# Hybrid encoder with grouped experts: the last tile's results in a buffer of their own, the others read back while it runs

## The chip, the cores and the metric

One core of a Trainium2 chip runs the whole kernel in one launch. The metric is the device time of that core in microseconds, as the median of three runs. SP and POOL below are the engines SyncE and GpSimd, PE is TensorE, ACT is ScalarE, DVE is VectorE. An entry such as "SPq" in a row is the engine's queue issuing a DMA.

## The reference

Two groups of 256 tokens (512 in all, 1024 wide, float32) go through two encoder layers with shared weights and a last norm. A layer is a modulated norm, two parallel attentions with gates, an output projection, and then a mixture of 16 experts of which each token takes two:

```python
for e in range(N_EXPERTS):
    a = jax.nn.silu(t @ w_gate[e]) * (t @ w_up[e])
    out = out + gate[:, e:e + 1] * (a @ w_down[e])
...
x = x + gate2 * grouped_moe(h2, w_router, router_bias, w_gate, w_up, w_down)
```

`gate` is zero but for the token's two experts, where it holds the normalized router scores. After the second layer comes `rms_norm(x, final_norm)`, and both groups are outputs.

## The kernel before

**Stages.** In each layer PE first forms four of the twelve blocks of the modulation (`ada_rows`, `ada_cols`, L811 and L830), then the projections, eight periods of attention with one further modulation block in most of them (L1019 to L1036), the merge, the output projection and the router. Every large product is computed as three products of split operands (high and low parts), which is why ACT makes a high part and DVE a low part of each weight slice before PE may use it.

**The experts.** DVE sorts the 1024 choices (512 tokens times two) by expert into tiles of at most 128 rows. A tile is one expert's: POOL gathers its rows from `rows_by_token`, PE, ACT and DVE compute gate, up and down, ACT copies the result to `y_row` (L1627), and POOL scatters its rows by the number of the choice to the DRAM buffer `y_by_choice` (1024 x 1024, `scatter`, L2450). Tiles run in pairs, and in this data there are 16 in each layer. The last one, number 1 of the last pair (`ends_here`), has its two down parts as its last work on PE.

**The read-back.** SP reads all of `y_by_choice` back into SBUF in four DMAs of 1 MB, one for each 128 tokens with both choices (`load_rows_back`, L675 to L682). It waits until both scatters of the last pair have landed (`y_stored`). Then ACT multiplies the first choice by its weight `gw[:, 0]` (`weigh_first` L1318, and L1679 at the end), DVE adds the second choice times `gw[:, 1]` (`combine` L1851, `gated_sum` L2389), and PE transposes the sum (L868) or adds it to the residual (L1234).

**Queues.** A DMA queue serves in order. SP's queue (q1 in the rows) carries all weights, and between the layers it stands as: modulation blocks 0 to 3, the four read-backs, then block `qa`, `kva`, `qb` and so on of the projections. `qa` is thus behind the read-back. Each block of weights has one of six ring slots of 2 MB, and SP issues it when PE has freed the slot (`used`). POOL's DMAs go to another queue (q0). In the attention of a layer SP loads modulation blocks 5 to 11 two to three periods ahead of PE's `ada_rows` of them, which PE runs between the attention's matmuls, in order.

**SBUF.** `zone` is used again and again: the read-back goes to its columns 0 to 8191, where the experts have two of their buffers of high parts (0 to 4095), the gathered rows and their split halves. `y_row` lies at 10240 to 12287.

**Order between the layers.** PE, ACT and POOL report to DVE (`arrived`), which clears the semaphores and lets them go on (L1866 to L1872). POOL reports before its last scatter. DVE then waits for `ada_cols` 0 to 3 (`ada_sum`), does the four sums of `combine`, the low part of weight group 0 (`low_part(0)`, which needs ACT's high part and so `qa`), and only then `add_gated` for the eight column blocks (L1847), from which the next norm follows.

## Time and profile before

| | us |
|---|---|
| median of 3 runs | 1549.5 |
| lowest, highest | 1547.37, 1552.57 |
| the profiled execution | 1550.57 |
| its span in the trace | 1548.7 |
| PE busy in the span | 1432.5 |
| DVE, ACT, POOL busy | 1006.8, 865.1, 122.4 |

PE is busy for 92% of the span, so what matters are the places where it stands still, and what ends each of these waits. The span is 1.9 us shorter than the device time of the same execution. Rows give a start in us from the span's start, a duration, the engine, the line, the operation, and in brackets how long the engine was idle before and what released it.

### The profile page before, as it was taken

What the parts mean: (1) busy time and instruction counts of PE and PEld (TensorE: products, weight loads), DVE (VectorE), ACT (ScalarE), POOL (GpSimd) and SP (SyncE); (2) the same over time, 40 slices, a digit from 0 to 9 for tenths busy, and PEclk for the clock granted to TensorE, in tenths of its full rate; (3) what the DMA queues carried; (4) which work ended last, traced back from release to release, by engine and by line L of the source; (5) the groups of instructions that cost most, each with busy time, mean ns of one, the idle gap of its engine ahead of it and who ended that gap; (6) DMA issues with size and microseconds to landing.
All of it is one profiled execution on the core that took longest, in us unless ns stands there. A gap on an engine that the chain in (4) does not pass through costs nothing. (4 is left out here: it accounts for less than half of the span.)

```text
span 1548.7 us, 19269 instructions
## 1 busy us (share of the span) xinstructions
PE 1432.5 (92%) x6810; PEld 1088.1 (70%) x6810; DVE 1006.8 (65%) x1256; ACT 865.1 (56%) x1232; POOL 122.4 (8%) x143
## 2 busy tenths in 40 slices
PE   5799989999889999999859999899997999999997
PEld 2677558887667777777537765688774877777775
DVE  1565685325388888888363929733255888888874
ACT  4632595323257777777354228822225577777764
POOL 1000000000021111122000000000000121111110
PEclk8899999999999999999969999999998999999998
DMA  9622761113359999999763138211145599999944
GB/s 325 233 101 104 271 219 55 55 55 109 127 187 353 364 374 357 363 354 361 263 220 109 55 118 321 106 55 55 57 161 194 204 368 369 364 367 361 360 177 167
DMA packets 148368, 341.49 MB, mean 220 GB/s; under 512 B 8351, under 2 KB 10545, under 8 KB 148176
## 3 DMA queue, kind: packets, MB, share of 16 engines
q1 hardware_dynamic: 136880, 317.20, 56.3%
q0 software_dynamic: 10704, 22.57, 4.1%
q10 hardware_dynamic: 720, 0.87, 0.2%
q8 instruction: 39, 0.64, 0.2%
q14 instruction: 25, 0.20, 0.0%
HBM read 333.08 MB, written 24.12 MB: 231 GB/s over the span
## 5 line engine op out<-in xcount | busy, mean ns | idle before, releaser
L778 PE MATMUL bank<-x_hi,w_lo 128*128 128x512 f32 x608 | 244.1, 402 | 19.7 <-DVE w_lo L1770 7.3
L779 PE MATMUL bank<-x_lo,w_hi 128*128 128x512 f32 x608 | 238.8, 393 | 0.0
L780 PE MATMUL bank<-x_hi,w_hi 128*128 128x512 f32 x608 | 238.8, 393 | 0.0
L2278 DVE TENSOR_TENSOR w_lo<-ring,x_lo 128x2048 fp32r<-128x2048 f32 x92 | 210.4, 2289 | 29.0 <-ACT x_lo L1586 28.6
L1586 ACT CAST zone_r<-ring 128x2048 fp32r<-128x2048 f32 x92 | 176.0, 1913 | 28.5 <-PE bank L1155 16.1
L1586 ACT CAST x_lo<-ring 128x2048 fp32r<-128x2048 f32 x92 | 176.1, 1918 | 26.3 <-PE bank L1170 14.6
L1153 PE MATMUL bank<-w_lo,zone_r 128*128 128x512 f32 x384 | 156.0, 406 | 0.0
L1770 DVE TENSOR_TENSOR w_lo<-ring,w_hi 128x1024 fp32r<-128x1024 f32 x84 | 102.2, 1221 | 81.6 <-ACT w_hi L1316 80.9
L778 PEld LDWEIGHTS bank<-x_hi,w_lo 128*128 128x128 f32 x608 | 115.3, 190 | 51.6 <-issue 23.0
L779 PEld LDWEIGHTS bank<-x_lo,w_hi 128*128 128x128 f32 x608 | 115.3, 190 | 26.3 <-issue 2.4
L780 PEld LDWEIGHTS bank<-x_hi,w_hi 128*128 128x128 f32 x608 | 115.1, 189 | 24.6
L1316 ACT CAST w_hi<-ring 128x1024 fp32r<-128x1024 f32 x84 | 87.3, 1046 | 26.7 <-PE bank L780 13.1
L1155 PE MATMUL bank<-zone_r 128*128 128x512 f32 x256 | 101.3, 396 | 0.0
L1154 PE MATMUL bank<-zone_r 128*128 128x512 f32 x256 | 100.9, 394 | 0.0
L1521 ACT ACTIVATE zone<-bank 128x512 f32<-128x512 f32 x32 | 19.1, 598 | 136.1 <-PE bank L780 136.0
L1154 PE MATMUL bank<-x_lo,zone_r 128*128 128x512 f32 x240 | 95.1, 396 | 0.0
L1155 PE MATMUL bank<-x_lo,zone_r 128*128 128x512 f32 x240 | 95.0, 396 | 0.0
L2278 DVE TENSOR_TENSOR w_lo<-ring,zone_r 128x2048 fp32r<-128x2048 f32 x32 | 73.4, 2292 | 21.7 <-ACT zone_r L1586 21.4
L1153 PEld LDWEIGHTS bank<-w_lo,zone_r 128*128 128x128 f32 x384 | 72.3, 188 | 15.5 <-issue 0.2
L2278 DVE TENSOR_TENSOR w_hi<-ring,zone_r 128x2048 fp32r<-128x2048 f32 x32 | 73.4, 2292 | 6.2 <-ACT zone_r L1586 6.0
L2443 POOL DMA_DIRECT2D rows_by_token<-zone x8 | 4.4, 548 | 826.6 <-ACT zone L1569 825.8
L2446 POOL DMA_INDIRECT zone<-rows_by_token,row_now x28 | 53.7, 1917 | 201.3 <-DMA y_by_choice<-zone,row_now 196.1
(316 smaller groups left out, 2766.4 us busy)
## 6 DMA issues: line engine op xcount, KB each, us to landing
ring<-in_w_gate SPq DMA_DIRECT2D x32, 2048.0 KB, 13.7
ring<-in_w_up SPq DMA_DIRECT2D x32, 2048.0 KB, 14.9
ring<-in_w_down SPq DMA_DIRECT2D x32, 2048.0 KB, 9.7
ring<-in_w_ada SPq DMA_DIRECT2D x24, 2048.0 KB, 13.5
ring<-in_w_in SPq DMA_DIRECT2D x16, 2048.0 KB, 7.9
ring<-in_w_out SPq DMA_DIRECT2D x4, 2048.0 KB, 7.7
zone<-y_by_choice SPq DMA_DIRECT2D x8, 1024.0 KB, 8.0
ring<-in_w_branch_a SPq DMA_DIRECT2D x2, 2048.0 KB, 8.3
```

The costliest lines, as they stand in the source:

```text
L778: mm(out, lo, x_first, start=start, stop=False)
L779: mm(out, hi, x_second, start=False, stop=False)
L780: return mm(out, hi, x_first, start=False, stop=stop)
L1153: mm(out, xg_hi[:, par, c, :], wv[:, c, :], start=(c == 0), stop=False)
L1154: mm(out, xg_lo[:, par, c, :], hi[:, k, :], start=False, stop=False)
L1155: ins = mm(out, xg_hi[:, par, c, :], hi[:, k, :], start=False, stop=(c == KC - 1))
L1316: nc.scalar.copy(w_hi[:, n % W_BUFS, :, :], group_view(ring[SLOT[b]], b, c)).then_inc(S["w_hi_ready"], 1)
L1521: af(gates[:, n % 2, :], ps[:, :], ACT.Sigmoid).then_inc(S["gate_ready"], 1)
L1586: nc.scalar.copy(part_hi[buf], ring[EXPERT_SLOTS[par][k]][:, h * 2048:(h + 1) * 2048])\
L1770: v.tensor_tensor(group_view(w_lo[SLOT[b]], b, c), group_view(ring[SLOT[b]], b, c), w_hi[:, n % W_BUFS, :, :].bitcast(F32), ALU.subtract). ...
L2278: v.tensor_tensor(w_low[EXPERT_SLOTS[par][k]][:, cols], ring[EXPERT_SLOTS[par][k]][:, cols], part_hi[buf].bitcast(F32), ALU.subtract)\
L2446: pool.indirect_dma_start(xg[:, par, :], None, h2_dram, bass.IndirectOffsetOnAxis(ap=index, axis=0), bounds_check=TOK - 1, oob_is_err=Fals ...
```

## The change

- There is a second DRAM buffer for each layer, `y_of_last_tile` (512 x 1024), with one row for each token. The last tile of the layer is scattered there, by token, and no longer to `y_by_choice`.
- `load_rows_back` now waits for the last tile's up parts on PE (`part_used`), for the scatter of the tile before it, and for the one before that, but not for the last tile's scatter. A new `load_last_back` waits for the last scatter and reads the new buffer in four DMAs of 512 KB into `got_last` (columns 8192 to 12287 of `zone`). Both stand at the same place of SP's queue, ahead of `qa`.
- `mask_last` computes, on DVE and ahead of each layer's expert loop, which choices are in the last tile, moves their weights from `gw` to `gw_last` and leaves zeros in `gw`. It has eight operations on 128 x 1 to 128 x 8 elements, all but one of which are waited for.
- The sum becomes two: first both choices with the masked weights (`first_sum`, `choices_sum`), then `got_last` times `gw_last` (`last_sum`, `gated_sum`). That is four more operations on 128 x 1024 elements at each end of the experts. Between the layers ACT and DVE do the first sums between the copies and sums of the modulation blocks.
- At the end ACT weighs all four row blocks ahead of its first `tok_rms`, and DVE does all four `choices_sum` ahead of the first `gated_sum`.
- Rows that no tile of a layer writes are still read and multiplied by a zero weight, so POOL fills `y_by_choice` and both new buffers with zeros, once, in layer 0: 16 DMAs of 512 KB from DRAM (1024 columns of zeros are added to the constants) to DRAM, issued when the fifth `v_ready` is there, which is when the projections are done and the attention begins. POOL waits for them all before it writes `rows_by_token`.
- One `memset` of 16 elements on DVE goes.

```diff
+        y_last = [nc.dram_tensor(f"y_of_last_tile{l}", (TOK, D), F32, kind="Internal").ap() for l in range(DEPTH)]
...
+            def load_last_back(pairs, layer):
+                sp.wait_ge(y_stored[1], pairs * 16 + 16)
+                nc.sync.sem_inc(sp_passed, 1)
+                for t in range(TT):
+                    sp.dma_start(got_last[:, t, :], y_last[layer - 1][t * P:(t + 1) * P, :]).then_inc(last_rows[t], 16)
+
             def load_rows_back(pairs, layer):
-                for par in range(2):
-                    sp.wait_ge(y_stored[par], pairs * 16 + 16)
+                sp.wait_ge(part_used, pairs * 12 + PARTS_BEFORE - 2)
+                sp.wait_ge(y_stored[0], pairs * 16 + 16)
+                sp.wait_ge(y_stored[1], pairs * 16)
                 nc.sync.sem_inc(sp_passed, 1)
                 for t in range(TT):
                     sp.dma_start(got_both[:, :, t, :],
...
                     if b == "qa" and layer:
                         load_rows_back(before, layer)
+                        load_last_back(before, layer)
...
-            def weigh_first(layer):
-
-                for t in range(TT):
-                    act.wait_ge(got_rows[t], layer * 16)
-                    af(got[0][:, t, :], got[0][:, t, :], ACT.Identity, scale=gw[:, 0, t:t + 1])\
-                        .then_inc(S["got_weighed"], 1)
+            def weigh_first(layer, t):
+
+                act.wait_ge(got_rows[t], layer * 16)
+                af(got[0][:, t, :], got[0][:, t, :], ACT.Identity, scale=gw[:, 0, t:t + 1])\
+                    .then_inc(S["got_weighed"], 1)
...
                     for i in range(ADA_FIRST):
+                        weigh_first(layer, i)
                         ada_copy(i)
-                    weigh_first(layer)
...
-                if t >= 2:
-                    tok_rms(t - 2)
-            for t in range(TT - 2, TT):
+            for t in range(TT):
...
+            def first_sum(own, t):
+
+                dve.wait_ge(S["got_weighed"], t + 1)
+                own.step(v.scalar_tensor_tensor(got[0][:, t, :], got[1][:, t, :], gw[:, 1, t:t + 1],
+                                                got[0][:, t, :], ALU.mult, ALU.add))
+
+            def last_sum(own, layer, t):
+
+                dve.wait_ge(last_rows[t], layer * 16)
+                own.last()
+                v.scalar_tensor_tensor(got[0][:, t, :], got_last[:, t, :], gw_last[:, t:t + 1], got[0][:, t, :],
+                                       ALU.mult, ALU.add).then_inc(S["mix_ready"], 1)
...
-                own.step(v.memset(by_tile[:, 0, :], 0.0))
...
+                    first_sum(own, 0)
+                    for i in range(ADA_FIRST - 1):
+                        first_sum(own, i + 1)
+                        ada_sum(own, i)
+                    last_sum(own, layer, 0)
+                    ada_sum(own, ADA_FIRST - 1)
+                    for t in range(1, TT):
+                        last_sum(own, layer, t)
+                    ada_finish(own, 0, 0, 4 * ADA_FIRST)
+                    combine(own, use)
...
+                def mask_last():
+
+                    own.step(v.tensor_scalar(sm[0][:, 0:1], end[:, NE - 1:NE], 0.5, NE / 2 - 0.75, ALU.mult, ALU.add))
+                    own.last()
+                    own.step(v.tensor_copy(sm[1][:, 0:1].bitcast(I32), sm[0][:, 0:1]))
+                    own.last()
+                    own.step(v.tensor_copy(sm[2][:, 0:1], sm[1][:, 0:1].bitcast(I32)))
+                    own.last()
+                    own.step(v.tensor_scalar(sm[0][:, 0:1], sm[2][:, 0:1], 2.0, 2.0, ALU.mult, ALU.add))
+                    own.last()
+                    own.step(v.tensor_scalar(sm[3][:, 0:2 * TT], slot_place[:, 0, :], sm[0][:, 0:1], None,
+                                             ALU.is_equal))
+                    own.last()
+                    weights = gw[:, :, :].rearrange("p j t -> p (j t)")
+                    own.step(v.tensor_tensor(sm[4][:, 0:2 * TT], weights, sm[3][:, 0:2 * TT], ALU.mult))
+                    own.last()
+                    own.step(v.tensor_tensor(weights, weights, sm[4][:, 0:2 * TT], ALU.subtract))
+                    own.step(v.tensor_tensor(gw_last, sm[4][:, 0:TT], sm[4][:, TT:2 * TT], ALU.add))
+                    own.last()
+
+                mask_last()
...
+            def choices_sum(t):
 
                 dve.wait_ge(S["got_weighed"], TT + t + 1)
                 own.step(v.scalar_tensor_tensor(got[0][:, t, :], got[1][:, t, :], gw[:, 1, t:t + 1], got[0][:, t, :],
+                                                ALU.mult, ALU.add))
+                own.last()
+
+            def gated_sum(t):
+
+                dve.wait_ge(last_rows[t], DEPTH * 16)
+                own.step(v.scalar_tensor_tensor(got[0][:, t, :], got_last[:, t, :], gw_last[:, t:t + 1], got[0][:, t, :],
...
+                    pool.wait_ge(S["v_ready"], 5)
+                    zeros = t_in["const"][:, CONST_COLS["zeros"][0]:CONST_COLS["zeros"][0] + D]
+                    for to in [y_dram] + y_last:
+                        for t in range(to.shape[0] // P):
+                            pool.dma_start(to[t * P:(t + 1) * P, :], zeros).then_inc(zero_out, 16)
+                    pool.wait_ge(zero_out, 16 * (2 + DEPTH) * TT)
...
-                send(rest, 1)
+                index = index_of(0, rest * 2 + 1, 1)
+                pool.wait_ge(y_ready, (before + rest) * 2 + 3)
+                nc.gpsimd.sem_inc(passed, 1)
+                pool.indirect_dma_start(y_last[layer], bass.IndirectOffsetOnAxis(ap=index, axis=0), y_row[:, 1, :],
+                                        None, bounds_check=TOK - 1, oob_is_err=False).then_inc(y_sent[1], 16)
```

POOL's program in layer 0 ahead of the experts; L2434 and L2439 (L2495 and L2500 after) make the table of relative positions, and the rows in between are all that POOL does before the tokens' rows are written. Before:

```order
L2434 DMA bias_by_distance<-bias 128x2048 [waits rel_ready]
L2439 DMA bias<-bias_by_distance 128x4x256 [waits rel_out]
L2439 DMA bias<-bias_by_distance 128x4x256
L2443 DMA rows_by_token<-zone 128x1024 [waits rows_ready] x4
L2446 DMA zone<-rows_by_token,row_i 128x1024 [waits index_ready,h2_out]
```

After:

```order
L2495 DMA bias_by_distance<-bias 128x2048 [waits rel_ready]
L2500 DMA bias<-bias_by_distance 128x4x256 [waits rel_out]
L2500 DMA bias<-bias_by_distance 128x4x256
L2506 DMA y_by_choice<-in_const 128x1024 [waits v_ready]
L2506 DMA y_by_choice<-in_const 128x1024 x7
L2506 DMA y_of_last_tile<-in_const 128x1024 x8
L2511 DMA rows_by_token<-zone 128x1024 [waits rows_ready,zero_out]
L2511 DMA rows_by_token<-zone 128x1024 [waits rows_ready] x3
```

The 16 DMAs of zeros stand between, and nothing else of POOL's moved.

DVE's program at the start of layer 1, where L1817 (L1829 after) is `ada_sum`, L1855 is the sum of both choices (L1866 after), and L1873 after is `last_sum`. Before:

```order
L1890 MEMSET zone 1x16
L1891 COPY cur<-params 128x68
L1817 TENSOR_REDUCE mod<-bank 128x8 x4
L1825 TENSOR_TENSOR mod<-mod,cur 128x32
L1830 SCALAR_TENSOR_TENSOR mul<-mod,cur 128x16
L1855 SCALAR_TENSOR_TENSOR zone<-zone,gw 128x1024 x4
L1770 TENSOR_TENSOR w_lo<-ring,w_hi 128x8x128
L1847 SCALAR_TENSOR_TENSOR xT<-bank,mod,xT 128x256 x16
```

After:

```order
L1911 COPY cur<-params 128x68
L1866 SCALAR_TENSOR_TENSOR zone<-zone,gw 128x1024 x2
L1829 TENSOR_REDUCE mod<-bank 128x8
L1866 SCALAR_TENSOR_TENSOR zone<-zone,gw 128x1024
L1829 TENSOR_REDUCE mod<-bank 128x8
L1866 SCALAR_TENSOR_TENSOR zone<-zone,gw 128x1024
L1829 TENSOR_REDUCE mod<-bank 128x8
L1873 SCALAR_TENSOR_TENSOR zone<-zone,ob_rms 128x1024
L1829 TENSOR_REDUCE mod<-bank 128x8
L1873 SCALAR_TENSOR_TENSOR zone<-zone,ob_rms 128x1024 x3
```

The first sums are now between the modulation's sums, and what is left after the last of these are three of the new operations.

DVE's program at the end of the kernel, where L2386 (L2438 after) builds the gate's diagonals and L2392 and L2396 are `gated_sum`. Before:

```order
L2386 TENSOR_SCALAR ring<-const,mod 128x128 x16
L2392 SCALAR_TENSOR_TENSOR zone<-zone,gw 128x1024
L2396 TENSOR_TENSOR zone<-zone,ring 128x1024
L2392 SCALAR_TENSOR_TENSOR zone<-zone,gw 128x1024
L2396 TENSOR_TENSOR zone<-zone,ring 128x1024
```

After:

```order
L2438 TENSOR_SCALAR ring<-const,mod 128x128 x16
L2444 SCALAR_TENSOR_TENSOR zone<-zone,gw 128x1024 x4
L2451 SCALAR_TENSOR_TENSOR zone<-zone,ob_rms 128x1024
L2455 TENSOR_TENSOR zone<-zone,ring 128x1024
L2451 SCALAR_TENSOR_TENSOR zone<-zone,ob_rms 128x1024
L2455 TENSOR_TENSOR zone<-zone,ring 128x1024
```

Four operations of 128 x 1024 stand ahead of the first `gated_sum`; what follows is as it was.

## Rows read from the trace of the kernel before

**Rows 1.** The page: the span, and the engines' busy time, share and instructions.

```profile
span 1548.7 us, 19269 instructions
PE 1432.5 (92%) x6810; PEld 1088.1 (70%) x6810; DVE 1006.8 (65%) x1256; ACT 865.1 (56%) x1232; POOL 122.4 (8%) x143
```

**Rows 2.** Timeline between the layers: start, duration, engine, line, operation, [idle <- releaser].

```profile
762.11 0.98 POOL L2451 DMA_INDIRECT y_by_choice<-zone,row_now  x1 [9.52 <-ACT zone L1627]
...
765.43 2.23 SPq L680 DMA_DIRECT2D zone<-y_by_choice  x4
...
776.70 1.15 ACT L1322 ACTIVATE zone<-zone,gw 128x1024 f32<-128x1024 f32 x1 [2.50 <-DMA zone<-y_by_choice]
779.27 1.15 ACT L1322 ACTIVATE zone<-zone,gw 128x1024 f32<-128x1024 f32 x1 [1.42 <-DMA zone<-y_by_choice]
784.78 3.88 ACT L1316 CAST w_hi<-ring 128x1024 fp32r<-128x1024 f32 x4 [4.36 <-DMA ring<-in_w_in]
```

**Rows 3.** Layer 0's last tile: POOL's timeline, then a window (last columns PEclk, DMA share, GB/s).

```profile
744.24 0.99 POOL L2451 DMA_INDIRECT y_by_choice<-zone,row_now  x1 [8.86 <-ACT zone L1627]
...
752.40 0.18 POOL L2463 COPY row_now<-row_i 128x1 int32 x1 [7.18 <-DMA y_by_choice<-zone,row_now]
...
755.00:757.00 2.00, 2.00 (x6) 1.52 (x6) 0.00 (x0) 0.00 (x0) 0.00 (x0) 0.50 0.67 256
```

**Rows 4.** Timeline at the end of the kernel, by engine.

```profile
1505.09 0.47 POOL L2463 COPY row_now<-row_i 128x1 int32 x1 [2.33 <-DMA y_by_choice<-zone,row_now]
...
1523.01 2.13 SPq L680 DMA_DIRECT2D zone<-y_by_choice  x4
...
1523.36 0.20 ACT L1664 ACTIVATE warm<-eps 128x1 f32<-128x1 f32 x1
1527.82 1.15 ACT L1681 ACTIVATE zone<-zone,gw 128x1024 f32<-128x1024 f32 x1 [4.25 <-DMA zone<-y_by_choice]
...
1529.08 1.28 DVE L2392 SCALAR_TENSOR_TENSOR zone<-zone,gw 128x1024 f32<-128x1024 f32 x1 [16.96 <-ACT zone L1681]
1530.40 1.22 DVE L2396 TENSOR_TENSOR zone<-zone,ring 128x1024 f32<-128x1024 f32 x1
```

**Rows 5.** Layer 0's first tile: DVE's timeline, and PE's row with its wait.

```profile
461.31 0.18 DVE L2369 RECIPROCAL four<-four 128x4 f32<-128x4 f32 x1
461.52 0.23 DVE L2372 TENSOR_TENSOR gw<-gw,four 128x4 f32<-128x4 f32 x2
...
465.57 2.29 DVE L2278 TENSOR_TENSOR w_lo<-ring,zone_r 128x2048 fp32r<-128x2048 f32 x1 [0.20 <-ACT zone_r L1586]
...
470.72 0.66 PE L1141 MATMUL bank<-const,root 128*128 128x128 f32 x4 [1.59 <-DVE root L2304]
```

**Rows 6.** A window in layer 0's attention: PE, PEld, DVE, ACT, POOL; PEclk, DMA share, GB/s.

```profile
181.00:189.00 8.00, 7.71 (x62) 4.57 (x63) 7.21 (x18) 7.25 (x26) 0.00 (x0) 1.00 1.05 385
```

**Rows 7.** The same attention: SP's loads, and three of PE's seven modulation blocks.

```profile
164.17 5.54 SPq L673 DMA_DIRECT2D ring<-in_w_ada  x3
...
191.11 1.93 PE L824 MATMUL bank<-ring,cs 128*32 128x512 f32 x16
...
199.15 1.92 PE L824 MATMUL bank<-ring,cs 128*32 128x512 f32 x16
...
207.18 1.92 PE L824 MATMUL bank<-ring,cs 128*32 128x512 f32 x16
```

**Rows 8.** DMA queues from 50 to 54 us: packets, MB, share of the 16 engines.

```profile
q0 software_dynamic: 242, 0.93, 63.7%
q1 hardware_dynamic: 254, 0.52, 39.1%
```

**Rows 9.** DMA queues from 749 to 750 us, beside two blocks of weights.

```profile
q1 hardware_dynamic: 122, 0.25, 78.4%
q0 software_dynamic: 47, 0.09, 22.3%
```

**Rows 10.** Last tile at the end: PE's row after a wait, and windows with PEclk third from last.

```profile
1509.18 0.79 PE L1168 MATMUL bank<-x_hi,zone_r 128*128 128x512 f32 x1 [2.28 <-DVE x_hi L2278]
...
1513.00:1515.00 2.00, 2.00 (x6) 1.51 (x6) 0.00 (x0) 0.00 (x0) 0.00 (x0) 0.50 0.00 0
1515.00:1517.00 2.00, 2.00 (x10) 1.61 (x9) 0.00 (x0) 0.00 (x0) 0.00 (x0) 0.94 0.00 0
```

More of the change, by code:

```diff
@@ L64 @@
                   ("expert_at", NE), ("later_at", NE), ("first_of", MAX_TILES),
-                  ("tok_no", 2 * TOK // P), ("by_expert", NE), ("bucket", 512)):
+                  ("tok_no", 2 * TOK // P), ("by_expert", NE), ("bucket", 512), ("zeros", D)):
     CONST_COLS[_name] = (_at, _n)
@@ L435, in build_trunk @@
         got = (part(0, 4096).rearrange("p (t d) -> p t d", t=TT), part(4096, 4096).rearrange("p (t d) -> p t d", t=TT))
+        got_last = part(8192, 4096).rearrange("p (t d) -> p t d", t=TT)
         rows_in = part(8192, 256).rearrange("p (b d) -> p b d", b=2)
@@ L493, in build_trunk @@
         gw = sb("gw", [P, 2, TT])
+        gw_last = ob_rms[:, 0, 0:TT]
         in_first = tmp[:, 1, :].rearrange("p (t n) -> p t n", t=TT)
@@ L541, in build_trunk @@
         got_rows = [sem(f"got_rows{t}") for t in range(TT)]
+        last_rows = [sem(f"last_rows{t}") for t in range(TT)]
+        zero_out = sem("zero_out")
         arrived = sem("arrived")
@@ L751, in _ @@
             load_rows_back(pairs, DEPTH)
+            load_last_back(pairs, DEPTH)
             for t in range(TT):
@@ L1262, in _ @@
                     .then_inc(in_rows, 16)
-            act.dma_start(bucket[0:BUCKETS, :], t_in["const"][0:BUCKETS, KEPT_W:CONST_W]).then_inc(in_rel, 16)
+            act.dma_start(bucket[0:BUCKETS, :], t_in["const"][0:BUCKETS, KEPT_W:KEPT_W + 512]).then_inc(in_rel, 16)
             act.dma_start(relb[0:BUCKETS, :], t_in["rel_bias"]).then_inc(in_rel, 16)
@@ L1849, in add_gated, with combine @@
                 freed(ins, use, key)
-            def combine(own, use, layer, nth):
-                for t in range(TT):
-                    dve.wait_ge(S["got_weighed"], nth * TT + t + 1)
-                    v.scalar_tensor_tensor(got[0][:, t, :], got[1][:, t, :], gw[:, 1, t:t + 1], got[0][:, t, :],
-                                           ALU.mult, ALU.add).then_inc(S["mix_ready"], 1)
+            def first_sum(own, t):
[7 more added lines that the diff above has]
+                                       ALU.mult, ALU.add).then_inc(S["mix_ready"], 1)
+            def combine(own, use):
                 low_part(0)
@@ L1889, in _ @@
                         dve.wait_ge(free[b], n + 1)
-                own.step(v.memset(by_tile[:, 0, :], 0.0))
                 own.step(v.tensor_copy(cur[:, :], params[:, layer, :]))
                 own.last()
-                for i in range(ADA_FIRST):
-                    ada_sum(own, i)
-                ada_finish(own, 0, 0, 4 * ADA_FIRST)
-                if layer:
-                    combine(own, use, layer, 0)
+                if layer == 0:
+                    for i in range(ADA_FIRST):
+                        ada_sum(own, i)
+                    ada_finish(own, 0, 0, 4 * ADA_FIRST)
+                else:
+                    first_sum(own, 0)
+                    for i in range(ADA_FIRST - 1):
+                        first_sum(own, i + 1)
+                        ada_sum(own, i)
+                    last_sum(own, layer, 0)
+                    ada_sum(own, ADA_FIRST - 1)
+                    for t in range(1, TT):
+                        last_sum(own, layer, t)
+                    ada_finish(own, 0, 0, 4 * ADA_FIRST)
+                    combine(own, use)
                     norm_rstd(own, use, 0)
@@ L2387, in _ @@
                         .then_inc(diag_ready, 1)
-            def gated_sum(t):
+            def choices_sum(t):
                 dve.wait_ge(S["got_weighed"], TT + t + 1)
                 own.step(v.scalar_tensor_tensor(got[0][:, t, :], got[1][:, t, :], gw[:, 1, t:t + 1], got[0][:, t, :],
+                                                ALU.mult, ALU.add))
[3 more added lines that the diff above has]
+                own.step(v.scalar_tensor_tensor(got[0][:, t, :], got_last[:, t, :], gw_last[:, t:t + 1], got[0][:, t, :],
                                                 ALU.mult, ALU.add))
@@ L2409, in _ @@
             dve.wait_ge(in_norm_row, 16)
+            for t in range(TT):
+                choices_sum(t)
             for t in range(3):
```

## Prediction, made before the changed kernel ran

> **What bounds the kernel now.** I read the page first: PE is busy for 1432.5 of 1548.7 us [rows 1], so an edit counts if it lengthens or shortens a stretch in which PE waits, or makes a new one. Then I read the timelines, engine by engine, at the four places that the change touches. The reader is to look there at the brackets: they name what came last.
>
> Between the layers the last scatter is issued at 762.11, SP reads back from 765.43, the third and the fourth MB are there at 776.70 and 779.27, and ACT then waits for `qa`, which lands at 784.78 [rows 2]. DVE's `low_part(0)` and its residual sums come behind that. So the chain is scatter, four MB, `qa`; the sums of the experts' rows are off it. At the end SP reads back from 1523.01, ACT gets the first MB at 1527.82 and DVE begins at 1529.08 [rows 4]; from there on DVE hardly stops. In the first tile of a layer PE waits 1.59 us for DVE [rows 5]. In the attention PE is busy for 7.71 of 8 us while the DMA engines are full at 385 GB/s [rows 6]. There is little room there for more traffic or a wait, and this decides the case.
>
> **The read-back between the layers.** New is that 4 MB are read while the last tile runs. SP is let go once the tile before has landed, at 752.4; the DMA engines are still at two blocks of weights until about 756.3 (a share of 0.67 in the stretch from 755 to 757) [rows 3]. At 2.57 us for a MB, the spacing of the third and the fourth [rows 2], the 4 MB end at about 767. ACT's four weighings (1.15 us each) and DVE's four sums go into idle time between the modulation's copies and sums. What is left behind the last scatter is 2 MB and `qa`. The time from SP's issue to the fourth landing was 13.8 us; at half the bytes it is 13.8 - 4 x 1.28 = 8.7 us, or 7.4 us going by the 4.8 us in which the first MB came at the end [rows 4]. `qa` follows 5.5 us later. So `qa` lands 12.9 to 14.2 us after the scatter has, where it was 19.35.
>
> When has the scatter landed? At 765.4 if nothing delays it. But it now shares the engines with the read-back until 767. Loaded engines kept the scatter issued at 744.24 until 752.40 [rows 3]: that would be 770.3 here. I take 767.5, just behind the last of the read-back. `qa` then lands at 767.5 + 13.5 = 781.0 and not at 784.8: **a gain of 3.8 us**, with 0.3 and 6.5 as the ends. DVE's other work there, the last of the four new sums, is over at about 778 and stays hidden.
>
> **The mask, once in each layer.** The nearest rows are DVE's operations just before: one that waits for the one before it takes 0.2 us from start to start, two that don't wait take 0.23 together [rows 5]. Eight operations with seven waits are 7 x 0.2 + 0.1 = 1.5 us. They stand ahead of DVE's weights for the second tile. DVE is late there: it works without a break but for one wait of 0.20 us, and PE's 1.59 us wait is for it [rows 5]. So 1.3 us pass to PE in each layer, and since PE sets the pace of all the tiles behind, they stay: **2.6 us lost**. Ends: 8 x 0.115 - 0.2 = 0.7 and 2.4 us a layer; a gain is out, as the operations are only added.
>
> The Trainium skill says in "VectorE: DVE Perf Modes", section "The DRAIN you can't avoid", that a semaphore after each operation costs nothing over one behind the last. The row with two unguarded operations in 0.23 us, half of the guarded spacing, does not fit this; by the page the mask would be 8 x 0.115 = 0.9 us, and the sum 1.2 us lower.
>
> **The end of the kernel.** The tile before has landed when POOL goes on at 1505.09 [rows 4], and the up parts are over before PE's down part at 1509.18 [rows 10]; so the early read-back starts between these and its 4 MB are there by 1522 at the latest. ACT can weigh when its table is loaded, at 1523.56, and not at 1527.82. The first row block is weighed at 1524.7, DVE starts at 1524.8 and needs 4 x 1.32 us (from one start to the next, 1529.08 to 1530.40 [rows 4]) for the sums of the choices, until 1530.1. Its first `gated_sum` started at 1529.08. The last tile's 512 KB blocks land from about 1526.5 and hide behind this. From there on DVE's list is as long as before. So the DMA wait that goes is replaced by DVE's own four operations: **1.0 us lost**, between 0 and 1.5.
>
> **The zeros.** They are 16 x 0.524 = 8.4 MB on POOL's queue, let go when the last `vb` block is done. At that moment, 164.17, SP issues blocks of 2.1 MB; PE needs the second and the third of them at 191.11 and 199.15 and the next at 207.18 [rows 7]. Alone they run at 0.385 MB/us [rows 6]. No row shows a transfer from DRAM to DRAM; the nearest is where POOL's queue brings the bias table back while SP's is full. In those 4 us POOL's queue moved 242 packets and 0.93 MB, SP's 254 packets and 0.52 MB [rows 8]: they take turns by packet, and POOL's packets have 4 KB, SP's 2 KB. Rows of zeros have 4 KB too. So the zeros run at 0.93 / 4 = 0.23 MB/us, and the weights at 0.13.
>
> POOL's queue starts late beside a full one: the scatter of 744.24 moved 47 packets from 749 to 750 [rows 3, 9]. So I let the zeros begin at 169, with 1.1 MB of SP's first block done; they take 8.4 / 0.2325 = 36 us, to 205. The second block has 3.1 MB before its end: 3.1 / 0.13 = 24 us, there at about 193.5, 2.4 us late. At 205 SP's queue has moved 1.1 + 4.7 = 5.8 MB; the rest of the third block, 0.5 MB, takes 1.3 us, so with 0.7 us to land it is there at 207.0, which is 207.0 - 199.15 = **7.8 us late in all**. The next comes at 212.4, before 207.18 + 7.8. PE runs its list in order, ACT and DVE live on what it delivers, and nothing later has slack for it.
>
> A wait of such a length also lowers the clock. After 2.28 us of waiting PE ran the last tile's down part at granted 0.50 (1.2 GHz) until about 1515.1 [rows 10], 5.9 us that hold 3.0 us of work at 2.4 GHz. I count that once: **2.9 us lost**, with 0 and 5.8 as ends.
>
> **Sum.** -3.8 + 2.6 + 1.0 + 7.8 + 2.9 = +10.5 us: the span goes from 1548.7 to 1559.2. The profiled execution took 1550.57 us, 1.1 us over the median of 1549.5; on the median the forecast is 1560.0 us.
>
> **Rivals.**
> - *The zeros stay hidden.* If SP's queue keeps 0.22 MB/us or more while they run, all blocks are in time: that is the point from which this decides. For it: beside two blocks of weights, a scatter got only 22.3% of the engines and SP's queue kept 0.25 MB/us [rows 9]. Against it: that is one small DMA, and the zeros are 16 in a row. Then -3.8 + 2.6 + 1.0 = -0.2: 1549.3 us, no slower than before.
> - *The queues share by bytes.* With 0.19 MB/us each, the first blocks are just in time and the later ones come 1 to 3.7 us late: +2 us on the rival before, 1551.3 us. The Trainium skill has a rule that points here ("DMA: Bandwidth & Descriptors", section "Queues, rings and completion order"): an engine changes queues only after a group of some 9 to 17 descriptors, which would make the turns about equal in bytes. [Rows 8] speak against it.
> - *DRAM to DRAM is slower.* If each packet of zeros takes a quarter longer, they end at 214, and the third block is there at 216, 17 us late: +19.7 us, 1569 us. With half as long again it is 1578.
> - *The good ends together.* Zeros hidden, the scatter undelayed (-6.5), the mask at 0.7 a layer, the end at +0.3: -4.8, 1544.7 us.
> - *The overlap doesn't come.* If the last scatter waits the full 8 us, the gain is 0.3 and not 3.8; +3.5 us on any of these.
>
> **How the numbers follow.** Forecast 45%, zeros hidden 18%, shared by bytes 12%, slower DRAM to DRAM 17%, the good ends 8%; the overlap lost is within each. A measurement of this kernel tells about 0.3%, 4.6 us, from no change. Slower by more than that are the forecast and slow zeros, 0.62; zeros hidden or shared by bytes are within, 0.30; 0.08 is faster. The range leaves out most of the good ends and the upper half of the slow zeros: 1546 to 1574.
>
> **What would show it.** In the profile after: PE waiting for `ring<-in_w_ada` at `ada_rows` between 190 and 215, q0 at about 0.23 MB/us there, and granted 0.5 behind it. PE's wait in a layer's first tile at 2.9 us and not 1.59. `qa` landing some 19 us after the last scatter's issue, where it was 22.7. At the end, DVE's first new sum at about 1.3 us behind ACT's table, and no DMA wait on ACT. The prediction falls if POOL's zeros drain without PE waiting for a block, or if the read-back between the layers starts only behind the last scatter.

## The result, and the profile after

The changed kernel takes 1563.4 us (median of 4 runs, 1561.9 to 1565.7) where the kernel before, run on the same chip, took 1550.5 us: a ratio of 1.0089, 95% interval 1.0069 to 1.011, or 13.0 us by the medians. The forecast was 1560.0 us, within 1546 to 1574. The profiled execution took 1561.86 us; its span stands against the 1548.7 us of [rows 1]. The head of its page:

```profile
span 1560.2 us, 19328 instructions
PE 1436.8 (92%) x6810; PEld 1088.8 (70%) x6810; DVE 1019.3 (65%) x1278; ACT 864.5 (55%) x1232; POOL 128.9 (8%) x159
```

PE's busy time rose by 4.3 us with the same 6810 matmuls: part of the loss is PE working at a lower clock, the rest is waiting. Where the 11.5 us of span are lost is best read by putting the same instruction of both traces side by side, in order of time:

| instruction | before | after | later by |
|---|---|---|---|
| PE, block of the modulation, the last one in [rows 7] | 207.18 | 217.14 | 10.0 |
| DVE, last operation on the experts' weights, ahead of the mask [rows 5] | 461.52 | 473.41 | 11.9 |
| PE, first transposes of the first tile in layer 0 [rows 5] | 470.72 | 483.81 | 13.1 |
| POOL, scatter of the tile before the last, layer 0 [rows 3] | 744.24 | 757.87 | 13.6 |
| POOL, last scatter, layer 0 [rows 2] | 762.11 | 773.12 | 11.0 |
| ACT, first `w_hi` of layer 1 [rows 2] | 784.78 | 795.51 | 10.7 |
| POOL, tile before the last landed, layer 1 [rows 4] | 1505.09 | 1516.36 | 11.3 |
| ACT, warm-up behind its table load [rows 4] | 1523.36 | 1533.45 | 10.1 |
| DVE, first sum with the gate behind it [rows 4] | 1529.08 | 1540.09 | 11.0 |

So 10.0 of the 11.5 us are there with PE's block of the modulation at 217 us. The rows there, PE's blocks of the modulation (start, duration, and in brackets the idle time before and what ended it), then the list of PE's waits from 100 to 260 us:

```profile
193.36 3.61 PE L839 MATMUL bank<-ring,cs 128*32 128x512 f32 x16 [2.56 <-DMA ring<-in_w_ada]
207.75 3.27 PE L839 MATMUL bank<-ring,cs 128*32 128x512 f32 x16 [4.63 <-DMA ring<-in_w_ada]
217.14 1.92 PE L839 MATMUL bank<-ring,cs 128*32 128x512 f32 x16
```
```profile
PE bank L839 <- DMA ring<-in_w_ada: 7.2, 2, 4.6
```

These answer to [rows 7]. The second and third block come late; 16 matmuls that take 1.92 us at the full clock take 3.61 and 3.27 us behind the two waits. The DMA queues from 185 to 195 us:

```profile
q0 software_dynamic: 676, 2.45, 61.7%
q1 hardware_dynamic: 675, 1.35, 39.1%
```

676 packets against 675. The counts are equal in short stretches too: in each of the 28 stretches of 1 us from 172 to 200 they differ by at most 5, at some 67 on either side. So the queues take turns one packet at a time, as [rows 8] did nearly for the bias table, and a data packet of POOL's zeros has 4096 bytes where one of the weights has 2048. The zeros move 0.245 MB/us, the weights 0.135.

The first tile of layer 0, DVE, from the last operation before the mask to the weights behind it, then PE:

```profile
473.41 0.23 DVE L2402 TENSOR_TENSOR gw<-gw,four 128x4 f32<-128x4 f32 x2
473.68 0.15 DVE L2407 TENSOR_SCALAR zone<-ends 128x1 f32<-128x1 f32 x1
...
474.99 0.16 DVE L2422 TENSOR_TENSOR ob_rms<-zone 128x4 f32<-128x4 f32 x1
475.27 2.29 DVE L2308 TENSOR_TENSOR w_lo<-ring,zone_r 128x2048 fp32r<-128x2048 f32 x1
```
```profile
478.95 0.49 PE L1168 MATMUL bank<-w_lo,zone_r 128*128 128x512 f32 x1 [0.87 <-issue]
483.81 0.66 PE L1156 MATMUL bank<-const,root 128*128 128x128 f32 x4 [1.81 <-DVE root L2334]
```

The mask is eight operations and moves DVE's next weights from 0.36 us behind the weights' last operation, in the kernel before (461.52 in [rows 5], then the row below), to 1.86 us.

```profile
461.88 2.29 DVE L2278 TENSOR_TENSOR w_lo<-ring,zone_r 128x2048 fp32r<-128x2048 f32 x1
```

PE waits 0.87 us, which the profile puts down to no engine, and 1.81 us for DVE, where it waited 1.59 us once. In layer 1 the same operation on the weights comes 10.4 us late and PE's transposes 11.6 us, so the mask takes 1.2 us of PE's time there as well.

Between the layers, POOL, SP and ACT:

```profile
757.87 0.99 POOL L2519 DMA_INDIRECT y_by_choice<-zone,row_now  x1 [8.85 <-ACT zone L1641]
765.98 0.18 POOL L2531 COPY row_now<-row_i 128x1 int32 x1 [7.12 <-DMA y_by_choice<-zone,row_now]
773.12 0.98 POOL L2572 DMA_INDIRECT y_of_last_tile<-zone,row_now  x1 [6.95 <-ACT zone L1641]
```
```profile
765.81 1.93 SPq L693 DMA_DIRECT2D zone<-y_by_choice  x4
780.57 2.43 SPq L685 DMA_DIRECT2D zone<-y_of_last_tile  x4
```
```profile
773.64 1.15 ACT L1336 ACTIVATE zone<-zone,gw 128x1024 f32<-128x1024 f32 x1 [1.37 <-DMA zone<-y_by_choice]
...
782.48 1.15 ACT L1336 ACTIVATE zone<-zone,gw 128x1024 f32<-128x1024 f32 x1 [1.19 <-DMA zone<-y_by_choice]
```
```profile
795.51 3.88 ACT L1331 CAST w_hi<-ring 128x1024 fp32r<-128x1024 f32 x4 [11.41 <-DMA ring<-in_w_in]
```

The last scatter is issued at 773.12, and SP goes on at 780.57, 7.45 us later; before, it was 3.3 us [rows 2]. `qa` is there 22.4 us behind the scatter's issue, 22.7 before. The overlap is real: four MB are asked for while the tile runs, and the last of them is there at 782.48, some 2 us behind the scatter. But it brings 0.3 us. That the last scatter itself comes only 11.0 us late, where the one before came 13.6 us late, is the clock: the last tile's down part, by stretches of 3 us (busy time of the engines, then the granted clock and the DMA share), in the kernel before and after:

```profile
751.00:754.00 3.00, 2.36 (x6) 1.88 (x7) 0.45 (x1) 0.00 (x0) 0.18 (x1) 0.50 1.04 393
```
```profile
765.00:768.00 3.00, 2.72 (x12) 2.23 (x13) 0.09 (x1) 0.00 (x0) 0.18 (x1) 1.00 1.04 406
```

1.2 GHz in the first, 2.4 GHz in the second. 2.6 of the 11.5 us are hidden by this in the profiled execution.

At the end, ACT and DVE:

```profile
1533.45 0.20 ACT L1678 ACTIVATE warm<-eps 128x1 f32<-128x1 f32 x1
1533.56 4.25 ACT L1695 ACTIVATE zone<-zone,gw 128x1024 f32<-128x1024 f32 x4
```
```profile
1534.80 5.25 DVE L2444 SCALAR_TENSOR_TENSOR zone<-zone,gw 128x1024 f32<-128x1024 f32 x4 [11.41 <-ACT zone L1695]
1540.09 1.28 DVE L2451 SCALAR_TENSOR_TENSOR zone<-zone,ob_rms 128x1024 f32<-128x1024 f32 x1
```

No DMA wait is left on ACT, and DVE's four sums (5.25 us) stand in its place: the first gated sum starts 6.64 us behind ACT's warm-up, where it was 5.72 us [rows 4].

### The profile page after: what moved, and what is told of

It reads as the page before. It is cut to its first block and busy times, and to the rows that moved or that the text cites. A ratio compares the mean times of both kernels' runs of the same rounds, so it can differ in the third digit from the quotient of the medians.

```text
span 1560.2 us, 19328 instructions
## 1 busy us (share of the span) xinstructions
PE 1436.8 (92%) x6810; PEld 1088.8 (70%) x6810; DVE 1019.3 (65%) x1278; ACT 864.5 (55%) x1232; POOL 128.9 (8%) x159
## 5 line engine op out<-in xcount | busy, mean ns | idle before, releaser
L1331 ACT CAST w_hi<-ring 128x1024 fp32r<-128x1024 f32 x84 | 87.4, 1047 | 33.7 <-PE bank L795 13.1
L2123 DVE TENSOR_TENSOR zone<-bank,zone 128x512 f32<-128x512 f32 x16 | 11.1, 692 | 88.2 <-PE bank L795 88.2
## 6 DMA issues: line engine op xcount, KB each, us to landing
ring<-in_w_ada SPq DMA_DIRECT2D x24, 2048.0 KB, 13.8
```

The costliest lines, as they stand in the source:

```text
L1331: nc.scalar.copy(w_hi[:, n % W_BUFS, :, :], group_view(ring[SLOT[b]], b, c)).then_inc(S["w_hi_ready"], 1)
```

## The experiments

The theory: the zeros cost 8 to 11 us because POOL's queue takes every second packet from the modulation's blocks; the mask costs 2 to 3, the end 1, and the read-back gives nearly nothing, since the scatter that it sits beside lands later. The rivals: the zeros are hidden and other parts lose the time; DRAM to DRAM traffic disturbs wherever it stands; queues share by bytes. "By the ratio" below is the ratio to the kernel before, less one, times 1550.6 us, with its 95% interval. By this measure the change itself is +13.8 us (10.7 to 17.1). "The zeros in a gap" is the changed kernel with its zeros at 300 us, further down.

**The zeros alone (`e1_before_zeros`).** The kernel before, with this added behind the bias table:

```diff
+ pool.wait_ge(S["v_ready"], 5)
+ for to in [y_dram] + y_last:
+     for t in range(to.shape[0] // P):
+         pool.dma_start(to[t * P:(t + 1) * P, :], zeros).then_inc(zero_out, 16)
+ pool.wait_ge(zero_out, 16 * (2 + DEPTH) * TT)
```

> The kernel before with the zeroing of the change alone: 16 transfers of 512 KB from the constants into the row buffers, at the change's place behind the last vb block. Nothing else of the change is in it. Theory (the zeros hold back the modulation's blocks): +10 to +11 us, that is 7.8 for the late blocks and 2.9 for the clock behind them, about 1561 us, with PE waiting for ring<-in_w_ada at ada_rows some 2.5 and then some 5 us. Rival (the zeros are hidden and the loss of the change comes from its other parts): within 2 us of before.

Measured: 1558.6 us against 1550.7, ratio 1.0053: +8.2 us (5.6 to 10.7). PE waits in two waits for the modulation's blocks:

```profile
PE bank L826 <- DMA ring<-in_w_ada: 7.4, 2, 3.8
```

The waits are 3.8 and 3.6 us, where 2.5 and 5 were expected. The zeros alone are most of the loss, and the 10 to 11 us are at the upper end of the interval. The block of 207.18 starts at 218.98 in this trace, 11.8 us late, but the span is only 7.6 us longer: PE is 11.6 us late at 744 us, 9.6 at 850 and 7.2 at 1530. What a late block costs there and what the whole kernel loses are thus two numbers, some us apart.

**The zeros later (`e2_zeros_late`).** The changed kernel with `pool.wait_ge(S["gate_ready"], 1)` in place of `S["v_ready"], 5`.

> The changed kernel with its zeros let go later, when the first gate of the merge is ready (some 280 us into the kernel), where the DMA engines are at 0 to 25 per cent. Theory: the whole price of the zeros goes, -10 to -11 us against the change, so 1552 to 1553 us, 2 to 3 us over before, and no PE wait for ring<-in_w_ada. Rival (writing DRAM from DRAM disturbs the loads wherever it stands): 1556 us or more. Rival (it was the other parts): 1562 us as the change.

Measured: 1555.8 us, by the ratio +5.3 us (3.1 to 7.3). The theory's 2 to 3 us missed, and its place shows why: the first gate was ready at 243 us and not at 280, and the zeros, on their way from 244 to 279, ran into the load of the next input block, issued at 263. ACT waits for that block, and PE behind it for DVE:

```profile
281.28 1.04 ACT L1331 CAST w_hi<-ring 128x1024 fp32r<-128x1024 f32 x1 [7.92 <-DMA ring<-in_w_in]
```
```profile
284.29 0.50 PE L793 MATMUL bank<-zone_r,w_lo 128*128 128x512 f32 x1 [3.45 <-DVE zone_r L2085]
```

DMA engines that are nearly idle on average have loads with deadlines all the same.

**The zeros in a gap (`e5_zeros_305`).** The same edit with `S["gate_ready"], 8`; POOL issues at 299.94.

> The changed kernel with its zeros let go at the eighth gate of the merge, at about 305 us. Before that point the second pair of input blocks has landed, and the next block is asked for at about 330 us. Theory: the zeros (22 us alone at 0.385 MB/us) then delay nothing, so the attention and the merge stand where they stood before, and what is left over the kernel before is the mask (+2.3), the end (+1.0) and the read-back (-0.3 to -3.8): 1550 to 1554 us. Rival (the zeros cost something by themselves wherever they are): 1555 us or more, with a PE wait behind 305 us that the kernel before has not.

Measured: 1552.9 us against 1550.7, by the ratio +0.8 us (-1.1 to 2.8). With nothing but the moment of the zeros changed, the ratio goes from 1.0089 to 1.0005. So the rival by which they cost something wherever they stand falls. Against this kernel the zeros at 243 us cost 4.5 us and at the change's own place 13.0. The zeros alone cost 8.2 us (5.6 to 10.7); the intervals of the 13.0 and the 8.2 overlap, and whether the difference is more than noise is open. What is left of the change is within the measurement of no effect; its parts follow.

**Zeros in smaller pieces.** Each transfer split by columns, into two (`e3_zeros_2k`) and into four (`e12_zeros_1k`, shown):

```diff
- pool.dma_start(to[t * P:(t + 1) * P, :], zeros).then_inc(zero_out, 16)
+ for at in range(0, D, D // 4):
+     pool.dma_start(to[t * P:(t + 1) * P, at:at + D // 4], zeros[:, at:at + D // 4]).then_inc(zero_out, 16)
```

> The changed kernel with each zeroing transfer split into two of half a row, so that its packets have 2 KB as the weights' have, at the same place and with the same bytes. Theory (the queues take turns packet by packet): the two queues then move equal bytes, 0.19 MB/us each, the zeros take 44 us, the first modulation blocks come nearly in time and the loss in the attention is 3 to 6 us and not 10: 1555 to 1559 us. Rival (the turns go by bytes, or the weights' share is set by something else): 1562 us as the change. Rival (twice the descriptors cost POOL and the rings more): over 1564 us.

> The changed kernel with each zeroing transfer split into four of a quarter row, at the change's place. In e3_zeros_2k the halves did not give packets of half the size (3.3 KB a packet on average), so the turns in bytes stayed. Theory (turns go packet by packet whatever the size): in the stretch from 185 to 195 us both queues move equal numbers of packets, and the bytes of q0 fall only as far as its packets get smaller. Rival (turns go by something that grows with the number of descriptors): the counts differ by over 20 per cent.

The halves measured +11.0 us by the ratio (7.3 to 14.7), in four executions: no gain that can be told from the change's own +13.8 (10.7 to 17.1), as the rival had it. In the trace PE's first wait fell to 0.73 us and the second rose to 7.33. But the halves did not give packets of 2 KB. From 185 to 195 us the queues stood like this with halves, and with quarters:

```profile
DMA packets 1417, 3.75 MB, mean 375 GB/s; under 512 B 157, under 2 KB 157, under 8 KB 1416
q0 software_dynamic: 708, 2.32, 62.8%
q1 hardware_dynamic: 708, 1.42, 39.6%
```
```profile
DMA packets 1598, 3.80 MB, mean 380 GB/s; under 512 B 283, under 2 KB 283, under 8 KB 1596
q0 software_dynamic: 799, 2.18, 58.9%
q1 hardware_dynamic: 797, 1.60, 43.8%
```

```profile
203.45 3.64 PE L839 MATMUL bank<-ring,cs 128*32 128x512 f32 x16 [4.05 <-DMA ring<-in_w_ada]
213.57 1.92 PE L839 MATMUL bank<-ring,cs 128*32 128x512 f32 x16
```

The block behind it starts at 213.57 and not at 217.14. It is one execution, of 1553.5 us, so its total says little.

**The mask alone (`e4_before_mask`).** The kernel before with `mask_last()` of the change at its place, the difference of the weights written to spare columns.

> The kernel before with the eight operations of the mask alone, at the change's place in each layer's first tile; the masked weights are computed into spare columns and not used. Theory: DVE's weights for the second tile come 1.5 us later and PE's list moves by 1.3 us in each layer, +2.6 us in all (0.7 to 2.4 a layer). Rival (the delay is taken up by DVE's slack in the tiles behind): within 0.5 us of before.

Measured: by the ratio +2.0 us (0.5 to 3.7). The interval's lower end is where the rival of a hidden mask ends, so the time alone hardly rules it out. The rows do: from the operation ahead of the mask to PE's first transposes it is 1.2 us more than in the kernel before, in either layer (460.81 to 471.20 against 461.52 to 470.72 in layer 0). Then, with the zeros in a gap, the same operations taken out of the first tile, and put where DVE waits 4.8 us for ACT in the last one (`e11_mask_late`):

```diff
+ own.step(v.tensor_copy(place_kept, slot_place[:, 0, :]))
...
-                mask_last()
                 low(0, 1, 0, 2, before * 12 + 4)
...
                         low(0, 1 - par, 1, buf[3], at + 3)
+                    else:
+                        mask_last()
```

> e5_zeros_305 with the mask alone moved to the last tile. Theory: 2.3 us under e5_zeros_305, level with the kernel before or up to 1 us under it. Rival: as e5_zeros_305.

Measured: by the ratio -0.8 us (-2.9 to 1.6), that is 1.6 us under the zeros in a gap. The intervals overlap; together with the run before and the last one below it fits 2 us. PE's wait in the first tile is back at 1.57 us.

**What the overlap is worth (`e6_rows_last`).** The zeros in a gap, and all six MB read back behind the last scatter:

```diff
                 sp.wait_ge(y_stored[0], pairs * 16 + 16)
-                sp.wait_ge(y_stored[1], pairs * 16)
+                sp.wait_ge(y_stored[1], pairs * 16 + 16)
```

> As e5_zeros_305, but all 6 MB are read back only when the last scatter has landed, so nothing is read while the last tile runs. Theory (the overlap is worth two MB less behind the scatter, but the scatter pays for it): the last scatter between the layers lands 3.3 us behind its issue and not 7.5, the input block lands 27 to 28 us behind the scatter's issue and not 22.4, +5 us there; at the end the first MB is there some 5 us behind SP and the four sums follow at 2.57 us each, +8 us: 13 us over e5_zeros_305 in all. Rival (the overlap is worth nothing, as the scatter's delay eats it): within 3 us of e5_zeros_305.

Measured: 1567.7 us, ratio 1.0101 (1.0086 to 1.0115), 14.9 us over the run with the zeros in a gap. The last scatter of layer 0, SP, and ACT behind it:

```profile
762.28 0.98 POOL L2572 DMA_INDIRECT y_of_last_tile<-zone,row_now  x1 [6.87 <-ACT zone L1641]
```
```profile
765.60 2.15 SPq L693 DMA_DIRECT2D zone<-y_by_choice  x4
```
```profile
790.01 3.88 ACT L1331 CAST w_hi<-ring 128x1024 fp32r<-128x1024 f32 x4 [9.97 <-DMA ring<-in_w_in]
```

With nothing beside it the scatter is through in 3.32 us again, and `qa` comes 27.7 us behind its issue, against 22.4 us in the changed kernel. So the overlap does give its four MB back. It has to pay with them for the two MB that the change reads more (six in all, four before) and for a scatter that lands 4.1 us later. In the kernel before, `qa` comes 22.7 us behind the issue. The larger part of the 14.9 us is at the end of the kernel: once the last scatter has landed there, the first sum with the gate starts after 15.4 us, and after 7.0 us with the zeros in a gap.

**`qa` ahead of the last read-back (`e7_qa_first`).** The zeros in a gap, and SP's order changed:

```diff
                     if b == "qa" and layer:
                         load_rows_back(before, layer)
+                    if b == "kva" and layer:
                         load_last_back(before, layer)
```

> As e5_zeros_305, but between the layers the first input block (qa) is asked for ahead of the wait for the last scatter and of the last tile's read-back; the order of the transfers is the only thing changed. Theory: w_hi is then ready before the sums, the sums of the last tile's rows and the transposes behind them set the time, and add_gated starts some 5 to 6 us earlier: -5.5 us against e5_zeros_305. Rival (the scatter now waits behind qa's 2 MB too, and with it the last read-back): -2 us to +2 us, with the scatter landing 10 us or more behind its issue.

Measured: 1548.2 us, ratio 0.9982 (0.9972 to 0.9993), 3.6 us under the zeros in a gap. `w_hi` starts 15.7 us behind the scatter's issue, and PE's first group of layer 1 40.5 us behind it, where it was 44.2. The scatter still lands in 7.5 us, so the rival falls. The theory's 5.5 us are too many: `w_hi` starts 7.5 us earlier, but PE's group only 3.7, because the sums of the last tile's rows come due next: DVE waits 4.05 us for the last of those rows in this trace.

**The choices' sums at the end, earlier (`e8_end_early`).** The zeros in a gap, and ACT's four weighings put ahead of its copies of the gate rows:

```diff
+            for t in range(TT):
+                act.wait_ge(got_rows[t], DEPTH * 16)
+                af(got[0][:, t, :], got[0][:, t, :], ACT.Identity, scale=gw[:, 0, t:t + 1])\
+                    .then_inc(S["got_weighed"], 1)
             for g in range(GROUPS):
                 for half in range(2):
                     ps = wait_full(act, final_use, ("gate_row", g, half))
```

> As e5_zeros_305, but at the end of the kernel ACT weighs the four row blocks ahead of its copies of the gate rows and of the table load, and not behind them; DVE then does the four sums of the choices while the last scatter and its read-back are under way. Theory: DVE's first gated_sum is then let go by the first block of the last read-back, some 3.5 us behind SP's issue, where it started 7.0 us behind it: -3 to -3.5 us against e5_zeros_305. Rival (the gate rows, now 4.3 us later, or ACT's roots set the time instead): within 1 us of e5_zeros_305.

Measured: 1549.3 us, ratio 0.9989 (0.9974 to 1.0003), 2.5 us under the zeros in a gap, a little less than the theory's 3 to 3.5. DVE now sums while the last scatter is on its way, and its gated sum is let go by the block that lands, 3.4 us behind SP's issue at 1518.42, where it was 7.0:

```profile
1515.46 5.25 DVE L2444 SCALAR_TENSOR_TENSOR zone<-zone,gw 128x1024 f32<-128x1024 f32 x4 [6.50 <-ACT zone L1673]
1521.82 1.29 DVE L2451 SCALAR_TENSOR_TENSOR zone<-zone,ob_rms 128x1024 f32<-128x1024 f32 x1 [1.11 <-DMA zone<-y_of_last_tile]
```

**Together.** First `qa` and the early sums (`e9_both`), then the late mask as well (`e10_best`):

> e5_zeros_305 with the two edits of e7_qa_first and e8_end_early together; the mask still stands in the first tile. Theory (the two places are 700 us apart and don't touch one another): -4.8 and -3.7 us add up, 8.5 us under e5_zeros_305, about 1544.5 us, ratio to before 0.9955 to 0.9975. Rival (part of either gain was the clock's chance): 1547 us or more.

> e9_both with the mask moved as well: its eight operations stand in the last tile, where DVE waits 4.8 us for ACT, and not in the first; one copy of eight columns is added ahead, so that the places survive. Theory: the mask's price of 2.3 us goes, 2 to 2.5 us under e9_both, about 1542 us, and PE's wait in the first tile is back at 1.6 us. Rival (the late place costs the last tile as much): as e9_both.

Measured: 1546.9 us, ratio 0.9969 (0.9956 to 0.9983), and 1542.2 us, ratio 0.9948 (0.9931 to 0.9965), against 1551.7 us for the kernel before. The first is 5.6 us under the zeros in a gap, where the two gains alone make 6.1; it is within the ratio expected, but 2.4 us over the 1544.5 us and 0.1 us under where the rival begins, so these two are not told apart. The mask's move brings 3.3 us by the ratios, and PE's wait in the first tile is 1.58 us. The last kernel is 8 us faster than the kernel before (5.4 to 10.7) and 21 us faster than the change as it was. Between its layers the block of the last tile is what DVE waits for:

```profile
777.97 1.28 DVE L1875 SCALAR_TENSOR_TENSOR zone<-zone,ob_rms 128x1024 f32<-128x1024 f32 x1 [3.20 <-DMA zone<-y_of_last_tile]
```

## Why the prediction held, and where it did not

| step | forecast | measured | where |
|---|---|---|---|
| zeros, with their clock | +7.8 +2.9 | +10.0 in the trace; +8.2 timed alone | PE's block at 217.14; the zeros alone |
| mask, both layers | +2.6 | +2.0 | the mask alone |
| end of the kernel | +1.0 | +0.9 | 6.64 against 5.72 us |
| read-back between the layers | -3.8 | -0.3 | 22.4 against 22.7 us |
| sum | +10.5 | +10.8 to 12.6; timed +13.0 by the medians, +13.8 by the ratio | |

**The zeros** went as told, and they carried the sum. Forecast was the second block at 193.5, 2.4 us late, and the third at 207.0; PE got them at 193.36, after a wait of 2.56 us, and at 207.75. The queue rates of 0.23 and 0.13 MB/us from [rows 8] were 0.245 and 0.135. The reasoning step that mattered was to count packets in 4 us of a bias table's transfer and not bytes. The Trainium skill ("DMA: Bandwidth & Descriptors", section "Queues, rings and completion order") has each engine go round the queues packet by packet, a packet being a group of descriptors. The trace agrees with the turn by packet, with 676 against 675 and equal counts in three kernels. What the prediction made of it for its rival, turns about equal in bytes, does not follow, since the packets of two queues can differ in size, and it isn't so here: 2.45 against 1.35 MB. The clock was counted as 2.9 us, in one stretch; it came in two, and the two slow groups of matmuls are 3.04 us longer than at the full clock. The waits were 0.6 us shorter than the 7.8.

**The mask** was priced from its neighbours at 1.5 us on DVE, and is that. PE's share was set at 1.3 us a layer. At PE's first transposes 1.2 us arrive (13.1 less 11.9 in the table at the top). The forecast wanted one wait of 2.9 us; there are two, of 0.87 and 1.81, in sum 2.7. The Trainium skill ("VectorE: DVE Perf Modes", section "The DRAIN you can't avoid") measured the same time for eight copies with a semaphore after each and with one behind the last. By that the prediction made the mask 0.9 us. This trace, of smaller operations, does not agree: the guarded operations of the mask start 0.18 to 0.27 us apart, and the one that waits for nothing starts 0.09 us behind its predecessor.

**The end** was right in size and in kind, as far as the first sum goes: a DMA wait replaced by DVE's own four sums.

**The step that failed is the gain of the read-back between the layers**, "I take 767.5, just behind the last of the read-back. `qa` then lands at 767.5 + 13.5". Both terms were too small. The scatter was to land 5.4 us behind its issue; it needs 7.45. In the runs with a read-back beside it, it needs 7.2 to 7.5 us: 7.49 us when issued 6.2 us behind the read-back's start (`qa` first), 7.45 us at 7.3 us (the changed kernel), 7.51 us at 9.0 us (zeros in a gap), 7.21 us at 9.8 us (the last kernel above). It does not end with the read-back, as the forecast had it: a scatter issued beside full engines costs about 4 us more by itself, which is what [rows 3] had shown with 8.2 us. Most of it is a late start. In these four traces the scatter's first packet moves 3.7 to 4.3 us behind its issue and its last one 6.6 to 6.9 us; with nothing beside it these are 1.5 and 2.9 us. And `qa` follows the landing after 14.9 us, not 13.5. Together 3.5 us, and the gain is gone. So the size of the rival "the overlap doesn't come", 0.3, is what was measured, but only 2.1 us of the 3.5 are the scatter's, which is all that the rival named. The other 1.4 us lie right behind the landing: in the 6 us from 780.57 the engines move 1.54 MB, in the 6 us from 765.43 in the kernel before 1.82 MB. From 782.57 to 784.57 SP's queue fills 94.1% of them with 0.49 MB, so its packets take longer. Why, no run shows.

The forecast of 1560.0 us was 3.4 us low, and these 3.5 us would have closed the gap. That is partly luck: in the profiled execution the last tile of layer 0 gained 2.6 us from the clock, and from 217 to 473 us another 1.9 us were lost. The granted clock shows most of it. The ten us with PE's last waits in the attention, before and after:

```profile
225.00:235.00 10.00, 7.09 (x41) 5.90 (x42) 6.79 (x19) 9.32 (x25) 0.00 (x0) 0.83 0.01 2
```
```profile
235.00:245.00 10.00, 7.33 (x35) 5.40 (x36) 6.81 (x19) 9.30 (x24) 0.00 (x0) 0.66 0.12 50
```

A mean of 0.66 and not 0.83 over ten us is 1.7 us of work at the full clock. The kernel with the zeros in a gap, whose zeros come only at 300 us, loses 1.8 us between its last block of the modulation and the merge too, and the two kernels built on it with `qa` first or the end earlier lose nothing there. So this is not the zeros' doing: kernels that do the same in this stretch differ in its clock.

Of the rivals, hidden zeros and shares by bytes are out, by the queue rows and by the zeros alone. Slower DRAM to DRAM packets are out: the zeros ran from 169 to 206 us, where 169 to 205 was told.

## What to carry to other kernels

A transfer that nothing waits for still has a price where another queue is full and has deadlines: count the packets of both queues in a stretch in which they compete, give each every second packet, and see which block then comes late. Put such a transfer by the deadlines of the loads, not by the average DMA share: the same 8.4 MB cost 8.2 us by themselves (13.0 in the changed kernel) at 165 us, 4.5 us at 243 us and nothing that could be measured at 300 us. And where work is pulled ahead of a scatter, price the scatter beside the traffic that this makes, and look at once for what comes due next; here the order of two loads and of four weighings was worth more than the overlap.

## What the runs showed that was not expected

And profiled spans of kernels that differ in one place differ by several us elsewhere (the tile before the last has landed at 1507.64 with the zeros in a gap, and at 1501.93 with only the end's order changed), and the last tile of layer 0 ran at 1.2 GHz in one trace and at 2.4 GHz in another where it has the same work (751 to 754 us before, 765 to 768 after). Parts of 2 us can't be told from two spans, and only just from the timed ratios.
